# Routing work moved between expert steps, first projection's waits split by bank, last expert's output projection ordered by halves

## What was changed

Six things are done. (1) The four matmuls of the conditioning row write 32 equal rows each instead of one, so that the copy out of the bank is one instruction on ScalarE and one on VectorE and needs no zeroed tile. (2) The first weight piece's high part is made before the columns of `hT` instead of after the first pair of them; the first chunk waits for two columns, and before banks 2 and 3 for the third and fourth; three filler matmuls ahead of it go. (3) The load of `spg_b` is issued later. (4) Of the small routing operations on VectorE, only those for the two choices and their normalising stay ahead of the first expert's token parts; the others stand behind the first, second and third step, and `last_picks` behind the fourth. (5) The last expert's output projection runs through all four pieces for its left half and then for its right half, and VectorE scales each half when it is done. (6) The left halves of the last spread are multiplied for all four token tiles ahead of the right halves.

```diff
--- before.py
+++ after.py
@@ -257,6 +257,7 @@
         s_back = [sem(f"outputs_back{t}") for t in range(T)]
         s_pick, s_pickT, s_spread = map(sem, ("last_pick_ready", "last_pick_turned", "last_spread_ready"))
         s_diag_w, s_last = sem("diag_w_ready"), sem("outputs_spread")
+        s_left = sem("last_left_half_done")
         s_t1, s_t2, s_sq3, s_t3, s_r3, s_t4, out_st = map(sem, (
             "y2_added", "x2_ready", "x2_squares", "x2_rms", "x2_r_ready", "out_ready", "out_stored"))
 
@@ -494,8 +495,6 @@
             nc.gpsimd.affine_select(out=ident[:], in_=ident[:], compare_op=ALU.not_equal, fill=1.0,
                                     base=0, pattern=[[-1, P]], channel_multiplier=1).then_inc(consts, 1)
 
-            nc.gpsimd.memset(ada0[:], 0.0).then_inc(s_zeroed, 1)
-
             def low(p, ready):
 
                 pool.wait_ge(hi_ready, ready)
@@ -586,8 +585,6 @@
             act_e.dma_start(w_s[:], sp_w[0].rearrange("h i j -> i h j")).then_inc(ws_in, 16)
             for t in range(T):
                 act_e.dma_start(xs[:, t, :], x[0, t * P:(t + 1) * P, :]).then_inc(x_in[t], 16)
-            act_e.dma_start(spg_b[:], sp_norm_g.broadcast_to([P, DS])).then_inc(spg_in, 16)
-
             act_e.wait_ge(s_vcols, 1)
             nc.scalar.activation(vcols[:, 0:K], vcols[:, 0:K], ACT.Silu).then_inc(s_silu_c, 1)
 
@@ -610,10 +607,8 @@
                 high(p, chunk_unit(p) if p < FIRST_MOE_PIECE else moe_unit(p))
 
             act_e.wait_ge(ada_used, 8)
-            act_e.wait_ge(s_zeroed, 1)
-            for j in (2, 3):
-                r = slice(32 * j, 32 * j + 1)
-                nc.scalar.activation(ada0[r, :], bank[r, 7, :], ACT.Copy).then_inc(s_ada_row, 1)
+            nc.scalar.activation(ada0[64:P, :], bank[64:P, 7, :], ACT.Copy).then_inc(s_ada_row, 1)
+            high1(0)
 
             act_e.wait_ge(s_mod1, 2)
             for k in range(K):
@@ -623,9 +618,10 @@
                 if k % 2:
                     act_e.wait_ge(s_modded, k + 1)
                     nc.scalar.activation(hT_hi[:, k, :], bank[:, k, :], ACT.Copy).then_inc(s_hThi, 1)
-                    high1(k // 2)
-
-            for p in range(4, 8):
+                    high1(k // 2 + 1)
+
+            act_e.dma_start(spg_b[:], sp_norm_g.broadcast_to([P, DS])).then_inc(spg_in, 16)
+            for p in range(5, 8):
                 high1(p)
             for t in range(T):
                 wait_bank(act_e, 0, t)
@@ -646,7 +642,7 @@
                 nc.scalar.activation(z[:, t, :], bank[:, t, :], ACT.Copy).then_inc(s_c, 1)
 
             act_e.wait_ge(s_mixed, 4)
-            act_e.wait_ge(s_zeroed, 3)
+            act_e.wait_ge(s_zeroed, 2)
             bias_rows(ada1, 1)
             bias_rows(ada2, 2)
             for j in range(2):
@@ -825,10 +821,7 @@
                 v.tensor_scalar(diag1[:, t, :], ident[:], r1[:, t:t + 1], None, ALU.mult).then_inc(s_diag1, 1)
 
             dve.wait_ge(ada_used, 8)
-            dve.wait_ge(s_zeroed, 1)
-            for j in range(2):
-                r = slice(32 * j, 32 * j + 1)
-                v.tensor_copy(ada0[r, :], bank[r, 7, :]).then_inc(s_ada_row, 1)
+            v.tensor_copy(ada0[0:64, :], bank[0:64, 7, :]).then_inc(s_ada_row, 1)
 
             dve.wait_ge(s_vcols, 2)
             dve.wait_ge(s_cols, 1)
@@ -1217,27 +1210,28 @@
                     v.tensor_scalar(last_pick[:, t, :], slot_iota[:], rankm[:, col:col + 1], comb[:, col:col + 1],
                                     ALU.is_equal, ALU.mult).then_inc(s_pick, 1)
 
+            low(moe_piece(0, 0), moe_piece(0, 0) + 1)
             for n in range(2):
                 weights_of_choice(n)
             normalise()
+            gated_act(0, 1, FIRST_MOE_PIECE + 8)
+            turned_low(3)
+            for n in (2, 4):
+                low(moe_piece(0, n), moe_piece(0, n) + 1)
+
+            dve.wait_ge(s_h2st, 16 * T)
+
+            dve_step_of(0, 0, keep=False)
             weights_of_experts()
             rows_of_places()
-            low(moe_piece(0, 0), moe_piece(0, 0) + 1)
+            dve_step_of(0, 1, stored=False)
             for n in range(2):
                 rows_of_choice(n)
+            dve_step_of(1, 0, stored=False)
             overflows_of_any()
             overflows_of_experts()
-            turned_low(3)
-            gated_act(0, 1, FIRST_MOE_PIECE + 8)
-            for n in (2, 4):
-                low(moe_piece(0, n), moe_piece(0, n) + 1)
+            dve_step_of(1, 1)
             last_picks()
-
-            dve.wait_ge(s_h2st, 16 * T)
-            dve_step_of(0, 0, keep=False)
-            dve_step_of(0, 1, stored=False)
-            dve_step_of(1, 0, stored=False)
-            dve_step_of(1, 1)
             with dve.Fori(2, 7) as i:
                 dve_step_of(i, 0)
                 dve_step_of(i, 1)
@@ -1246,7 +1240,12 @@
             dve.wait_ge(s_pickT, 1)
             for t in range(T):
                 v.tensor_scalar(diag_w[:, t, :], ident[:], w_tok[:, t:t + 1], None, ALU.mult).then_inc(s_diag_w, 1)
-            keep_outputs(1, moe_piece(15, 4), 16 * 7)
+
+            dve.wait_ge(y_stored[1], 16 * 7)
+            for half, done, count in ((0, s_left, 1), (1, piece_used, moe_piece(15, 4))):
+                dve.wait_ge(done, count)
+                cols = slice(half * BANK, (half + 1) * BANK)
+                v.tensor_tensor(y_rows[:, 1, cols], bank[:, 6 + half, :], g2_b[:, cols], ALU.mult).then_inc(s_yev, 1)
 
             def ov_expert(e):
 
@@ -1335,7 +1334,8 @@
                     u = ada_units[0][k]
                     pe.wait_ge(landed[u % RING], 16 * (u // RING + 1))
                     for j in range(4):
-                        m = mm(bank[32 * j:32 * j + 1, b, :], vcols[:, k:k + 1], ring[:, u % RING, j * BANK:(j + 1) * BANK],
+
+                        m = mm(bank[32 * j:32 * j + 32, b, :], vcols[:, k:k + 1].broadcast_to([P, 32]), ring[:, u % RING, j * BANK:(j + 1) * BANK],
                                start=(k == 0), stop=(k == K - 1))
                     m.then_inc(ada_used, 1)
                     between(k)
@@ -1378,7 +1378,7 @@
             pe.wait_ge(s_silu_c, 1)
             ada(7, in_ada0)
             pe.wait_ge(s_wsT_sb, 2)
-            pe.wait_ge(s_ada_row, 4)
+            pe.wait_ge(s_ada_row, 2)
             turn_ada(ada0, 4).then_inc(s_cols, 1)
             for k in (5, 6, 7, 4):
                 if k == 4:
@@ -1407,10 +1407,13 @@
 
                 for q in range(4):
                     p = 4 * n + q
-                    if n == 0:
-                        pe.wait_ge(s_hT, max(2 * q + 2, 4))
+                    if n == 0 and q != 1:
+                        pe.wait_ge(s_hT, 2 * q + 2)
                     pe.wait_ge(lo_pool, p + 1)
                     for b in range(4):
+                        if n == 0 and q == 0 and b > 1:
+
+                            pe.wait_ge(s_hT, b + 1)
                         if q == 0 and b > 1 and before_last_banks:
                             before_last_banks(b)
                         tile = slice(b * P, (b + 1) * P)
@@ -1429,8 +1432,6 @@
                     if between:
                         between(q)
 
-            pe.wait_ge(s_hT, 1)
-            keep_clock_up(0, 3)
             chunk(0, 0, True)
             pe.wait_ge(s_hT, K)
             chunk(1, 4, True)
@@ -1645,10 +1646,17 @@
             pe.wait_ge(s_fTlo, E)
             pe.wait_ge(s_yev, 2 * (E - 1))
 
-            def last_waits(k):
-                if k % 2 == 0:
-                    pe.wait_ge(lo_dve, 4 + STEP_UNITS * 15 + k // 2 + 1)
-            out_proj([moe_piece(15, k) for k in range(4)], last_waits)
+
+            for half in range(2):
+                for k in range(KF):
+                    if half == 0 and k % 2 == 0:
+                        pe.wait_ge(lo_dve, 4 + STEP_UNITS * 15 + k // 2 + 1)
+                    m = three(bank[:, 6 + half, :], (fT_hi[:, k, :], fT_lo[:, k, :]),
+                              weights(moe_piece(15, k), slice(0, BANK))(half), k == 0, k == KF - 1)
+                    if half == 1:
+                        m.then_inc(piece_used, 1)
+                if half == 0:
+                    m.then_inc(s_left, 1)
             pe.wait_ge(s_spread, 1)
 
             def ov_pe_tile(e, j, tile):
@@ -1695,12 +1703,13 @@
             overflow(pe, ov_pe_tile, (ov_pe, OV_TILES * OV_PE),
                      tile_skip=lambda e, j: ((e * OV_TILES + j) * OV_PE, OV_PE), after=ov_read)
 
+            pe.wait_ge(s_yev, 2 * E - 1)
+            for t in range(T):
+                mm(bank[:, 2 * t, :], last_spread[:, t, :], y_rows[:, 1, 0:BANK], start=True, stop=False)
             pe.wait_ge(s_yev, 2 * E)
             pe.wait_ge(s_diag_w, T)
             for t in range(T):
-                for half in range(2):
-                    mm(bank[:, 2 * t + half, :], last_spread[:, t, :], y_rows[:, 1, half * BANK:(half + 1) * BANK],
-                       start=True, stop=False)
```

(1 more changed line is left out.)

## The computation

```python
for l in range(DEPTH):                      # DEPTH = 1, SEQ = 512, D_MODEL = 1024
    ada = c_act @ w_ada[l] + b_ada[l]
    sh1, sc1, g1, sh2, sc2, g2 = jnp.split(ada, N_ADA, axis=-1)

    h = modulate(rms_norm(x, norm1_g[l]), sh1, sc1)
    proj = h @ w_in[l]
    b_gate, c_gate, hc, u, v = jnp.split(proj, split_pts, axis=-1)
    y_conv = short_gated_conv(b_gate, c_gate, hc, conv_w[l], conv_b[l])
    y_sp = spatial_gating(jax.nn.gelu(u), jax.nn.gelu(v), sp_norm_g[l], sp_w[l], sp_b[l])
    y = jnp.concatenate([y_conv, y_sp], axis=-1).reshape(bsz, seq, N_MIX_HEADS, HEAD_DIM)
    y = rms_norm(y, mix_out_g[l].reshape(N_MIX_HEADS, HEAD_DIM)).reshape(bsz, seq, D_MIX)
    x = x + g1[:, None, :] * (y @ w_out[l])

    h2 = modulate(rms_norm(x, norm2_g[l]), sh2, sc2)
    x = x + g2[:, None, :] * moe(h2, router_w, router_b, exp_w_gate[l], exp_w_up[l], exp_w_down[l])
return rms_norm(x, final_g)

# moe: combine is top 2 of the 16 experts, from one of four groups, weights normalised
for e in range(N_EXPERTS):
    act = jax.nn.silu(hf @ w_gate[e]) * (hf @ w_up[e])      # 1024 -> 512
    out = out + combine[:, e:e + 1] * (act @ w_down[e])     # 512 -> 1024
```

## Where the time went without the edit

| | |
|---|---|
| median of 3 runs | 555.9 us (554.79 to 556.77) |
| time of the profiled execution | 557.93 us |
| span of the profiled execution | 556.0 us |
| TensorE busy | 516.4 us (93%) |
| VectorE busy | 448.3 us (81%) |
| ScalarE busy | 304.3 us (55%) |
| GpSimd busy | 126.5 us (23%) |
| mean DMA rate | 307 GB/s |
| longest waits of TensorE past 10 us | 5.5 us for `xT_lo`, 2.1 us for `hT_lo`, 1.8 us for `y_back`, 1.5 us for `y_rows` |

### One profiled run, no edit

The page is one execution under the profiler, slowest core; times in us unless marked ns, Lnnn a source line. Parts: engine busy times, 40 slices in busy tenths (PEclk is TensorE's granted clock), DMA queues, the critical chain, the costliest instruction groups (busy, mean ns, idle before and its releaser), DMA issues.

```text
span 556.0 us, 6960 instructions
## 1 busy us (share of the span) xinstructions
PE 516.4 (93%) x2434; PEld 407.5 (73%) x2435; DVE 448.3 (81%) x479; ACT 304.3 (55%) x385; POOL 126.5 (23%) x83
## 2 busy tenths in 40 slices
PE   1689999999989999987999999999999999999974
PEld 0168888877867886765888888888888888888731
DVE  1138997866965628999999999999999999999647
ACT  3148404234051209255877778777787778777413
POOL 0018971177430213030111011101111011000140
PEclk9999999999989999997999999999999999999998
DMA  8999827749972423286999999999999999991193
GB/s 326 410 394 416 327 77 286 299 182 377 401 268 79 155 77 114 114 295 222 347 386 426 401 406 409 408 426 406 408 422 418 420 415 414 418 351 41 39 335 156
DMA packets 36842, 170.59 MB, mean 307 GB/s; under 512 B 4346, under 2 KB 5442, under 8 KB 21972
## 3 DMA queue, kind: packets, MB, share of 16 engines
q1 hardware_dynamic: 30096, 153.15, 69.8%
q0 software_dynamic: 3312, 12.06, 5.8%
q10 hardware_dynamic: 3412, 5.08, 2.6%
HBM read 158.20 MB, written 12.08 MB: 306 GB/s over the span
## 4 chain that ended last, share of the span: by engine, by line
PE 81%; DVE 9%; DMA 5%; ACT 1%; issue 1%; SPq 1%; POOL 1%; DVEq 0%; POOLq 0%
PE bank L1398 24%; PE bank L1400 24%; PE bank L1399 24%; DMA ring<-in_w_ada 4%; PE bank L1565 2%; DVE ring_lo L1101 2%; DMA y_back<-y_dram,row_of 2%; PE bank L1591 1%; DVE h_tok L973 1%; PE bank L1539 1%; PE bank L1361 1%; PE bank L1444 1%; DVE out_sb L1300 1%; PE bank L1338 1%; PE bank L1496 1%
## 5 line engine op out<-in xcount | busy, mean ns | idle before, releaser
L607 ACT ACTIVATE w_hi<-ring 128x1024 fp32r<-128x1024 f32 x220 | 218.9, 1058 | 46.4 <-DVE hT_lo L944 15.5
L1101 DVE TENSOR_TENSOR ring_lo<-ring,w_hi 128x2048 fp32r<-128x2048 f32 x96 | 215.4, 2284 | 11.6 <-ACT w_hi L607 11.5
L1398 PE MATMUL bank<-w_hi,xT_hi 128*128 128x512 f32 x256 | 102.2, 399 | 6.7 <-DVE xT_lo L1106 5.5
L502 POOL TENSOR_TENSOR ring_lo<-ring,w_hi 128x1024 fp32r<-128x1024 f32 x28 | 80.3, 2895 | 89.7 <-ACT w_hi L607 89.7
L1400 PE MATMUL bank<-ring_lo,xT_hi 128*128 128x512 f32 x256 | 100.4, 392 | 0.0
L1399 PE MATMUL bank<-w_hi,xT_lo 128*128 128x512 f32 x256 | 100.3, 392 | 0.0
L1398 PEld LDWEIGHTS bank<-w_hi,xT_hi 128*128 128x128 f32 x256 | 48.6, 190 | 17.0 <-DVE xT_lo L1106 6.0
L507 POOL COPY tok_now<-tok_of 128x1 int32 (+1 forms) x15 | 12.5, 838 | 204.3 <-PE bank L1565 182.1
L1400 PEld LDWEIGHTS bank<-ring_lo,xT_hi 128*128 128x128 f32 x256 | 48.5, 189 | 10.5
L1399 PEld LDWEIGHTS bank<-w_hi,xT_lo 128*128 128x128 f32 x256 | 48.6, 190 | 9.5
L1398 PE MATMUL bank<-w_hi,hT_hi 128*128 128x512 f32 x128 | 50.8, 397 | 2.2 <-DVE hT_lo L932 2.1
(11 more groups left out here) (241 smaller groups left out, 655.0 us busy)
## 6 DMA issues: line engine op xcount, KB each, us to landing
ring<-in_exp_w_gate SPq DMA_DIRECT2D x32, 1024.0 KB, 8.3
ring<-in_exp_w_up SPq DMA_DIRECT2D x32, 1024.0 KB, 7.7
ring<-in_exp_w_down SPq DMA_DIRECT2D x32, 1024.0 KB, 8.4
ring<-in_w_ada SPq DMA_DIRECT2D x24, 1024.0 KB, 14.6
ring<-in_w_in SPq DMA_DIRECT2D x10, 1024.0 KB, 18.5
y_dram<-y_rows SPq DMA_DIRECT2D x15, 512.0 KB, 9.2
ring<-in_w_out SPq DMA_DIRECT2D x4, 1024.0 KB, 8.6
xs<-in_x ACTq DMA_DIRECT2D x4, 512.0 KB, 7.4
```

Of the source, the lines that this page charges most:

```text
L502: nc.gpsimd.tensor_tensor(low_of_piece(p), raw_of(p), w_hi[:, p % SLOTS, :].bitcast(F32), ALU.subtract).then_inc(lo_pool, 1)
L607: nc.scalar.activation(w_hi[:, p % SLOTS, :], raw_of(p), ACT.Copy).then_inc(hi_ready, 1)
L1101: v.tensor_tensor(ring_lo[u][:], ring[:, u, :], w_hi[:, p % SLOTS:p % SLOTS + 2, :].bitcast(F32) .rearrange("p a n -> p (a n)"), ALU.subtr ...
L1398: mm(out_ap, a_hi, b_hi, start=first, stop=False)
```

## Expected

The prediction took TensorE to bound the kernel in its long middle. Opening 2.5 us, routing 4.3 us and tail 0 us off 555.9 us gave 549.1 us; it predicted 549.0 us, range 546.0 to 552.5.

## On the chip

New time over old: 0.9846, so faster.

The changed kernel takes 547.1 us (median of 4 runs, 546.74 to 549.07); the kernel before, on the same chip, 556.3 us (4 runs, 554.79 to 556.77). The ratio is 0.9846, with a 95% interval of 0.9815 to 0.9877: faster by 1.5%, or 6.8 to 10.3 us.

What follows compares the result with a forecast made beforehand.

Steps and rivals of the forecast that it cites:

- TensorE bounds the middle, so only its waits pay: Long middle: in a late expert step TensorE is busy 17.80 of 17.80 us, so only its waits at three places pay.
- Opening, 3.7 us earlier, 1.2 us given back to the clock: Before the first projection matmul (42.05 us): start 3.7 us earlier, some 1.2 us lost to the lower clock, 2.5 us lasting.
- The single copy: Opening, conditioning row copies: one copy per engine instead of two, worth 0.7 us.
- The earlier split and the start after one pair: Opening: first weight split ahead of the columns, about 1 us; start after one pair of columns, about 2 us.
- the filler matmuls go; the same would here take back some 1.2 us: Opening: without fillers, the lower clock seen after a gap near 162 us (matmuls 0.43 us apart) costs some 1.2 us.
- that clock term: Opening: the lower clock takes back some 1.2 us of the 3.7 us gained.
- Routing, start 4.6 us earlier and 1.7 us of clock kept, less 2 us of new waits, net 4.3: First expert's tokens: eight small operations ahead instead of 34, start at 249.6 instead of 254.18 us; net 4.3 us gained.
- Tail, 0 us: Last matmuls wait for gathered rows (8.97 us); a projection with its left half scaled earlier runs beside the gather: 0 us.
- The sum: Whole kernel: 555.9 - 2.5 - 4.3 - 0 = 549.1 us, from opening, routing and tail.
- The way to a slower kernel: First four steps: VectorE passes on all 6 us, clock drops (3 us), opening's gain lost: about 558.5 us; slower 0.02.

## Looking back

### Why the prediction was right, and where its terms were off

It forecast 549.0 us, from 546.0 to 552.5, and 547.1 us was measured. The main cause of the gain is that small routing operations on VectorE no longer stand between TensorE and the first looped expert's tokens. With their order alone changed the kernel took 551.6 us, 0.84% less than before (0.58 to 1.11%), and TensorE's wait for the tokens' low parts fell from 5.49 to 0.97 us. Before, VectorE did 3.8 us of such operations while the tokens' high parts were ready and TensorE stood. The second cause is the earlier opening: with it alone 551.25 us, 0.77% less (0.47 to 1.07%). The product of the ratios of the three parts alone, 0.9923, 0.9916 and 0.999, is 0.983, within the interval of the whole (0.9815 to 0.9877): the parts add up.

- **TensorE bounds the middle, so only its waits pay: right.** The busy times of the engines stayed within 4 us of before, and the gain lies in stages where TensorE waited or ran at the lower clock.
- **Opening, 3.7 us earlier, 1.2 us given back to the clock: right in sum, wrong in its terms.** The first projection matmul started 3.47 us earlier in the changed kernel. Of these, 1.0 us was not forecast: the last conditioning unit landed earlier, since a load of 256 KB had been moved out of the way (with it put back the rows' copy starts at 33.60 us, without it at 32.61). The single copy gave 0.7 us, as forecast. The earlier split and the start after one pair gave 1.75 us instead of 3: the split now waited for its weights until 34.64 us, and delayed the columns. That 3.47 us came so near to 3.7 is luck: one gain was missing from the sum, and another was put too high.
- **The step that failed is "the filler matmuls go; the same would here take back some 1.2 us".** The forecast carried the low clock behind a wait of 2.1 us near 162 us over to the opening. There the clock stayed granted in full (1.00 from 32 to 60 us, matmuls of 0.40 us). TensorE turned columns from 33.91 to 37.65 us without the fillers and idled 0.93 us. With the `spg_b` load put back it idled 1.67 us there, and the matmuls still took 0.39 us. So 3.5 us lasted, not 2.5.
- **The evidence for that clock term, the slow matmuls near 162 us, was the one profile's own.** In the kernels with the routing or the tail alone changed, whose code up to there is that of before, the clock stayed at 1.00 behind the same wait. The profile of before was therefore 1.65 us longer at that place than the others; with the 0.95 us of the tail, this is why its span is 10.5 us above that of the changed kernel, where the stages that the change touched give 7.9.
- **Routing, start 4.6 us earlier and 1.7 us of clock kept, less 2 us of new waits, net 4.3: right, each term within 0.5 us.** Measured: the loop's first token matmul came 4.49 us earlier after the router, matmuls behind it took 0.39 us instead of 0.63, and the new waits were 1.55 us (with the moved operations spread over ten steps in place of four the same stretch took 310.96 us instead of 312.51). Net, from the router to the gather of the stored rows, 316.94 us became 312.51: 4.4 us, which leaves about 1.5 us for the clock. That the lower clock goes with the long wait is seen in the kernels with one part alone: with the opening alone the wait of 5.49 us stayed, and matmuls of 0.63 us followed it; with the routing order alone it was 0.97 us, and the clock stayed at 1.00 from 250 to 340 us.
- **Tail, 0 us: right.** The half-by-half projection and the reordered last spread, without the rest, gave 555.7 us, ratio 0.999 (0.9968 to 1.0011). It removed the wait of 1.5 us for the scaled rows, but the end hangs on rows gathered from memory. The end of the profiled execution was 0.95 us shorter, yet as short with the old tail (28.53 and 28.54 us from the first gather) as with the new (28.61), and with the new tail 29.27 and 29.71 us in two other profiles.
- **The sum** was 6.8 us; the stages gave 3.5 + 4.4 = 7.9 us, the ratio of the times 8.6 us (6.8 to 10.3), and the medians 9.2. What the times hold beyond 7.9 us is within that interval and stays open.

The way to a slower kernel, VectorE passing on all of the moved work with the clock falling again, didn't come: of some 6 us moved, 1.55 us reached TensorE, the one new wait seen is 0.62 us long, and the clock stayed at 1.00 from 250 to 340 us.

### What to carry to other kernels

Look for work that nobody waits for soon, standing ahead of something on which the bounding engine waits now: moving it is worth the wait, and the slow clock behind it. Spread it by the room that a step has (here 0.86 us, three or four operations of 0.25 us), not by program blocks: three behind each of ten steps, instead of up to ten behind each of four, was worth a further 1.5 us in the traces. And check a clock fall or a slow read in one profile against a second execution before building a term on it.

### What the runs showed of the hardware

- A small operation of VectorE can be held for the whole of a GpSimd operation. In the changed kernel with the `spg_b` load put back, a 128 x 8 product on VectorE took 2.35 us and ended 0.02 us after GpSimd's subtraction of 2.35 us; in the profiles where that subtraction started behind it, it took 0.17 us. Larger operations show it in all eight profiles: VectorE's scaled sum of two 128 x 2048 units in SBUF took 2.35 us alone and 4.4 us beside GpSimd's subtractions, which grew from 2.4 to 4.1 us. Whoever makes the first weight split earlier brings the two together when the weights land early. The Trainium skill, "SBUF — State Buffer", section "Who interferes with whom", says that a VectorE instruction with both inputs in SBUF contends with a GpSimd instruction that reads SBUF. Its section "Summary: rules for kernel authors" says that the second one to issue is blocked until the first finishes. By these rules the product (both inputs in SBUF) is held, while the copies and subtractions from a bank beside the same GpSimd work keep their 0.69 us; the traces agree on both. That holding GpSimd back cures it in the opening stays open, since the weights landed later in the run that tried it.
- The clock behind the same wait of 2.1 us fell in one profile (0.57 of full in the 4 us behind it) and stayed in full in the others with the same code there. The Trainium skill, "TensorE: Matmul & The Clock Gate", section "What's actually happening", says of a kernel's start that the same kernel shows 6, 11 or 14 slow matmuls from run to run; here such a difference stands in the middle of the kernel, and the starts were not compared. The kernel before ran from 554.56 to 558.04 us in 16 runs, with a mean granted clock from 0.987 to 0.994.
